# First mixer norm and first gate/up tiles in halves of 256 tokens, three bf16 pieces for the sums of 28 norms, four PSUM banks for one projection

**Profile.** How to read it: one execution, slowest core, us unless ns; L and a number is a source line. 1 busy time by engine, 2 the same in 40 slices (tenths; PEclk the granted TensorE clock), 3 DMA queues, 4 the chain that set the end, 5 groups by cost and what they waited for, 6 DMA issues and landing times.

```text
span 2412.7 us, 31189 instructions; the slowest of 8 cores (2394.5 to 2412.7 us)
## 1 busy us (share of the span) xinstructions
PE 2317.9 (96%) x12178; PEld 1076.0 (45%) x12412; DVE 1538.6 (64%) x2431; ACT 1146.6 (48%) x1792; POOL 218.4 (9%) x412
## 2 busy tenths in 40 slices
PE   5968999999999999999999999999999999999997
PEld 2433444444444444444444444444444444444444
DVE  4455758679837982746667735866993599355255
ACT  4556536445434553365354654644544264424034
POOL 1000110000100010000101000000000001010110
PEclk9988999999999999999999999999999999999998
DMA  9996876544545454567754476654444445466564
GB/s 214 206 189 121 167 139 137 99 83 71 84 70 83 71 83 70 83 122 162 133 109 83 81 169 127 139 107 78 69 80 71 77 69 92 69 107 141 92 97 111
DMA packets 112738, 262.60 MB, mean 109 GB/s; under 512 B 12112, under 2 KB 47184, under 8 KB 112592
## 3 DMA queue, kind: packets, MB, share of 16 engines
q0 software_dynamic: 58752, 192.18, 47.9%
q1 hardware_dynamic: 53840, 68.42, 10.1%
HBM read 422.29 MB, written 17.83 MB: 182 GB/s over the span
## 4 chain that ended last, share of the span: by engine, by line
PE 92%; DMA 2%; ACT 2%; DVE 2%; issue 1%; SPq 0%; POOL 0%; DVEq 0%; ACTq 0%
PE ps L970 92%; DMA sb_R<-x 1%; DMA ud<-sb_ust 1%; ACT sb_Y L756 1%; ACT sb_hT L756 0%; DVE sb_R L506 0%; ACT sb_xT L873 0%; DVE sb_R L518 0%; DVE sb_R L516 0%; ACT sb_xT L532 0%; ACT sb_sgF L616 0%; DVE sb_lnQ L434 0%; DVE sb_lnS L432 0%; DVE sb_hT L618 0%; ACT sb_vbt L681 0%
## 5 line engine op out<-in xcount | busy, mean ns | idle before, releaser
L970 PE MATMUL ps<-sb_xT,sb_wF 128*128 128x512 bf16 x5508 | 1229.5, 380 | 18.4 <-ACT sb_xT L532 10.7
L970 PEld LDWEIGHTS ps<-sb_xT,sb_wF 128*128 128x128 bf16 x5632 | 549.0, 98 | 682.9 <-issue 18.9
L970 PE MATMUL ps<-sb_hT,sb_wF 128*128 128x512 bf16 x2581 | 575.4, 379 | 3.6 <-issue 0.5
L618 DVE TENSOR_TENSOR sb_hT<-ps,sb_sgF 128x512 bf16<-128x512 f32 x352 | 242.6, 689 | 411.8 <-PE ps L970 390.7
L616 ACT ACTIVATE sb_sgF<-ps 128x512 f32<-128x512 f32 x352 | 209.7, 596 | 504.8 <-PE ps L970 502.1
L970 PEld LDWEIGHTS ps<-sb_hT,sb_wF 128*128 128x128 bf16 x2640 | 257.5, 98 | 314.1 <-issue 4.8
L425 ACT ACTIVATE sb_lnX<-sb_R 128x512 f32<-128x512 f32 (+1 forms) x231 | 140.6, 614 | 356.0 <-DVE sb_R L597 202.1
L597 DVE TENSOR_TENSOR sb_R<-sb_R,ps 128x512 f32<-128x512 f32 (+1 forms) x264 | 176.6, 669 | 182.6 <-PE ps L970 178.0
L970 PE MATMUL ps<-sb_xT,sb_wM 128*128 128x512 bf16 x992 | 232.2, 389 | 40.7 <-ACT sb_xT L873 24.2
L543 ACT ACTIVATE sb_R<-sb_R,sb_cst 128x512 f32<-128x512 f32 (+1 forms) x262 | 199.4, 793 | 10.1 <-DVE sb_R L518 5.5
L354 POOL DMA_DIRECT2D sb_wF<-wgu x198 | 104.7, 529 | 1080.7 <-PE ps L970 1080.7
(11 more groups left out here) (104 smaller groups left out, 1326.9 us busy)
## 6 DMA issues: line engine op xcount, KB each, us to landing
sb_wF<-wgu POOLq DMA_DIRECT2D x198, 512.0 KB, 5.5
sb_wF<-wd POOLq DMA_DIRECT2D x120, 352.0 KB, 4.5
sb_x<-ud SPq DMA_DIRECT2D x128, 287.5 KB, 6.7
sb_wM<-win POOLq DMA_DIRECT2D x32, 512.0 KB, 7.6
sb_wM<-wout POOLq DMA_DIRECT2D x32, 512.0 KB, 6.5
ud<-sb_ust SPq DMA_DIRECT2D x64, 144.0 KB, 6.5
sb_Y<-sb_Y SPq DMA_DIRECT2D x112, 64.0 KB, 3.6
y<-sb_R SPq DMA_DIRECT2D x12, 512.0 KB, 6.5
```

Source lines behind the costliest of these rows:

```text
L618: S.op("dve", lambda e: e.tensor_tensor(out=hT[:, jj, h * NT:(h + 1) * NT], in0=ps[:, bu, :], in1=sgF[:, i, :], op=ALU.mult), reads=[("PS" ...
L970: r = self.e.matmul(*a, **k)
```

**Starting point.**

| what | value |
|---|---|
| time, median of 3 (lowest to highest) | 2414.7 us (2412.09 to 2418.18) |
| profiled execution: own time, span of the slowest core | 2414.25 us, 2412.7 us |
| spans of the 8 cores | 2394.5 to 2412.7 us, mean clock 0.988 to 0.992 |
| busy PE / VectorE / ScalarE | 2317.9 (96%) / 1538.6 (64%) / 1146.6 us (48%) |
| chain that ended last | PE 92%; DMA, ScalarE, VectorE 2% each |
| window 100 to 180 us | PE busy 61.87 us, clock 0.91 |
| window 180 to 202 us | PE busy 11.40 us, VectorE 20.55 us, clock 0.68 |
| float32 matmuls of 512 columns on lnS and lnQ | 120 records |

**Computes.**

```python
for i in range(DEPTH):                       # DEPTH = 4
    j = i // N_MIXERS
    if i % N_MIXERS == 0:
        mix = conformer_conv(x, a_w_in[j], ..., a_w_out[j], a_b_out[j])
    else:
        mix = multiscale_pool(x, p_w[j], p_b[j], p_scale[j])
    x = layer_norm(alpha * x + mix, ln1_g[i], ln1_b[i])
    x = layer_norm(alpha * x + swiglu(x, ffn_w_gate[i], ffn_w_up[i], ffn_w_down[i]),
                   ln2_g[i], ln2_b[i])

def layer_norm(x, g, b):
    mu = mean(x); xc = x - mu; var = mean(xc * xc)
    return xc * rsqrt(var + 1e-5) * g + b

def swiglu(x, w_gate, w_up, w_down):
    return (silu(x @ w_gate) * (x @ w_up)) @ w_down
```

**Patch.** Four things are done. In 28 of the norms over 512 tokens the float32 sums are split into three bf16 pieces (high, middle, low), and each float32 matmul becomes three bf16 matmuls that add up in one bank; each split takes two ScalarE copies and two VectorE subtractions. The norm of the first mixer (layer 0, q = 0) subtracts, multiplies and writes out in two halves of 256 tokens, the first half boosted by 60. The first three gate/up tiles of the first feed-forward stage run by halves too, first half of all three, then second half. The output projection of the first quarter rotates through four PSUM banks in place of two.

```diff
+        onesb = sb("onesb", [128, 128], BF16)
 ...
         def RK(c, q, part=None):
-            if q < 3:
+            if q in (1, 2):
                 return [("R", c, q)]
             return [("R", c, q, p) for p in ((0, 1) if part is None else (part,))]
+
+        def XK(pr, k, h, part=None):
+            if (pr, h) != (0, 0):
+                return [("XT", pr, k, h)]
+            return [("XT", 0, k, 0, p) for p in ((0, 1) if part is None else (part,))]
 ...
+            S.op("dve", lambda e: e.memset(onesb[:], 1.0 / D), writes=[("OB",)], dur=0.2, boost=BOOST)
 ...
+        FIRST = 60.0
+
+        def pieces(t, tk):
+
+            i = flip("lnX")
+            p = lnX[:, i, :].bitcast(BF16)
+            hi, mid, lo = p[:, 0:NT], p[:, NT:NP], t.bitcast(BF16)[:, 0:NT]
+            S.op("act", lambda e: e.activation(out=hi, in_=t, func=AF.Copy), reads=tk, writes=[("LX", i)], dur=0.65)
+            S.op("dve", lambda e: e.tensor_tensor(out=t, in0=t, in1=hi, op=ALU.subtract),
+                 reads=tk + [("LX", i)], writes=tk, dur=DV)
+            S.op("act", lambda e: e.activation(out=mid, in_=t, func=AF.Copy), reads=tk, writes=[("LX", i)], dur=0.65)
+            S.op("dve", lambda e: e.tensor_tensor(out=lo, in0=t, in1=mid, op=ALU.subtract),
+                 reads=tk + [("LX", i)], writes=tk, dur=DV)
+            return (hi, mid, lo), ("LX", i)
 
-        def ln_finish(st, tiles, banks, out):
+        def ln_finish(st, tiles, banks, out, split=False, halves=None):
 ...
-            def mm(e):
-                e.matmul(ps[:, bm, 0:n], onesm, s_, start=True, stop=True)
-                return e.matmul(ps[:, bq, 0:n], onesm, q_, start=True, stop=True)
-            S.op("pe", mm, reads=sk + qk + [("C0",)], writes=[("PS", bm), ("PS", bq)], dur=1.75 * n / NT)
+            if split:
+                for t, tk, bk in ((s_, sk, bm), (q_, qk, bq)):
+                    three, pk = pieces(t, tk)
+
+                    def mm(e, three=three, bk=bk):
+                        ins = None
+                        for j in range(3):
+                            ins = e.matmul(ps[:, bk, :], onesb[:], three[j], start=(j == 0), stop=(j == 2))
+                        return ins
+                    S.op("pe", mm, reads=tk + [pk, ("OB",)], writes=[("PS", bk)], dur=3 * PE_MM)
+            else:
+                ...
 ...
+            if halves is not None:
+                for p in range(2):
+                    cs = slice(p * NH, (p + 1) * NH)
+                    S.boost += 8 * STEP + FIRST
+                    for c in range(8):
+                        z, zk = tiles[c][0][:, cs], RK(c, halves, p)
+                        for w, wk, op in ((s_, sk, ALU.subtract), (q_, qk, ALU.mult)):
+                            S.op("dve", lambda e, z=z, w=w, op=op, cs=cs: e.tensor_tensor(out=z, in0=z, in1=w[:, cs], op=op),
+                                 reads=zk + wk, writes=zk, dur=0.36)
+                        out(c, p)
+                        S.boost -= STEP
+                    S.boost -= FIRST
+                return
 ...
-            ln_finish(st, tiles, banks, ln2_out(q, L, part))
+            ln_finish(st, tiles, banks, ln2_out(q, L, part), L < DEPTH - 1 or q < 2)
 ...
-            def up(hf, jj, h, slot):
+            def up(hf, jj, h, slot, part=None):
 ...
-                    for jj in range(HJ):
+                    ahead = 3 if apart and hs == (0,) else 0
+                    slots = [ringF.get(("gu", pr, L, hf, jj)) for jj in range(ahead)]
+                    for part in range(2):
+                        for jj in range(ahead):
+                            up(hf, jj, 0, slots[jj], part)
+                            if part:
+                                ringF.load()
+                    for jj in range(ahead, HJ):
 ...
-        FREE = {"in": (0, 1), "cv": 2, "o": (2, 3), "ln": (2, 3), "st": 2, "st1": 2}
+        FREE = {"in": (0, 1), "cv": 2, "o": (0, 1, 2, 3), "ln": (2, 3), "st": 2, "st1": 2}
 ...
-                b = bk["o"][c % 2]
+                b = bk["o"][c % len(bk["o"])]
 ...
-            ln_finish(bk["st1"], tiles, bk["ln"], ln1_out(q, L))
+            ln_finish(bk["st1"], tiles, bk["ln"], ln1_out(q, L), L > 0 or q > 1, 0 if (q, L) == (0, 0) else None)
 ...
-            ln_finish(st, tiles, banks, ln1_out(q, L))
+            ln_finish(st, tiles, banks, ln1_out(q, L), True)
```

More of the change, by code:

```diff
@@ L481, in ln_finish, with mm @@
             n = width(st)
-            def mm(e):
-                e.matmul(ps[:, bm, 0:n], onesm, s_, start=True, stop=True)
-                return e.matmul(ps[:, bq, 0:n], onesm, q_, start=True, stop=True)
-            S.op("pe", mm, reads=sk + qk + [("C0",)], writes=[("PS", bm), ("PS", bq)], dur=1.75 * n / NT)
+            if split:
[8 more added lines that the diff above has]
+            else:
+                def mm(e):
+                    e.matmul(ps[:, bm, 0:n], onesm, s_, start=True, stop=True)
+                    return e.matmul(ps[:, bq, 0:n], onesm, q_, start=True, stop=True)
+                S.op("pe", mm, reads=sk + qk + [("C0",)], writes=[("PS", bm), ("PS", bq)], dur=1.75 * n / NT)
             i = flip("lnX")
@@ L528, in r_tiles, with to_xT @@
             return [(R[:, c, lo:hi], RK(c, q, part)) for c in range(8)]
-        def to_xT(c, q, g, b):
+        def to_xT(c, q, g, b, part=None):
             pr, h = divmod(q, 2)
-            S.op("act", lambda e: e.activation(out=xT[:, pr, c, h * NT:(h + 1) * NT], in_=rq(c, q),
+            lo, hi = span(q, part)
+            S.op("act", lambda e: e.activation(out=xT[:, pr, c, lo - pr * NP:hi - pr * NP], in_=R[:, c, lo:hi],
                                                func=AF.Identity, bias=b, scale=g),
-                 reads=RK(c, q) + [("C0",)], writes=[("XT", pr, c, h)], dur=0.86)
+                 reads=RK(c, q, part) + [("C0",)], writes=XK(pr, c, h, part), dur=0.86 if part is None else 0.5)
         def to_R(c, q, g, b, keys, part=None):
             lo, hi = span(q, part)
-            if part == 1 and c in (3, 7):
+            if q == 3 and part == 1 and c in (3, 7):
                 S.op("dve", lambda e: e.tensor_scalar(out=R[:, c, lo:hi], in0=R[:, c, lo:hi], scalar1=g, scalar2=b,
@@ L547, in ln1_out, with out @@
         def ln1_out(q, L):
-            def out(c):
-                to_xT(c, q, col("g1", 8 * L + c), col("b1", 8 * L + c))
-                to_R(c, q, col("ag1", 8 * L + c), col("ab1", 8 * L + c), [("CD", "ag1"), ("CD", "ab1")])
+            def out(c, part=None):
+                to_xT(c, q, col("g1", 8 * L + c), col("b1", 8 * L + c), part)
+                to_R(c, q, col("ag1", 8 * L + c), col("ab1", 8 * L + c), [("CD", "ag1"), ("CD", "ab1")], part)
             return out
@@ L599, in down @@
                      reads=[("PS", b)] + RK(c, q, part), writes=RK(c, q, part), dur=tt(n), boost=EVICT)
-            def up(hf, jj, h, slot):
+            def up(hf, jj, h, slot, part=None):
                 bg, bu = bank(), bank()
+                lo, hi = span(h, part)
+                n = hi - lo
+                fast = 1.0 if n == NT else 0.55
                 def mm(e, off, b):
@@ L606, in mm @@
                     for k in range(8):
-                        ins = e.matmul(ps[:, b, :], wF[:, slot, off + k * 128:off + (k + 1) * 128],
-                                       xT[:, pr, k, h * NT:(h + 1) * NT], start=(k == 0), stop=(k == 7))
+                        ins = e.matmul(ps[:, b, 0:n], wF[:, slot, off + k * 128:off + (k + 1) * 128],
+                                       xT[:, pr, k, lo:hi], start=(k == 0), stop=(k == 7))
                     return ins
-                xk = [("XT", pr, c, h) for c in range(8)]
+                xk = [i for c in range(8) for i in XK(pr, c, h, part)]
                 S.op("pe", lambda e: mm(e, 0, bg), reads=[("WF", slot)] + xk,
-                     writes=[("PS", bg), ("FSEQ",)], dur=8 * PE_MM)
+                     writes=[("PS", bg), ("FSEQ",)], dur=8 * PE_MM * fast)
                 S.op("pe", lambda e: mm(e, 1024, bu), reads=[("WF", slot)] + xk,
-                     writes=[("PS", bu), ("FSEQ",)], dur=8 * PE_MM)
+                     writes=[("PS", bu), ("FSEQ",)], dur=8 * PE_MM * fast)
                 i = flip("sgF")
-                S.op("act", lambda e: e.activation(out=sgF[:, i, :], in_=ps[:, bg, :], func=AF.Silu),
+                S.op("act", lambda e: e.activation(out=sgF[:, i, 0:n], in_=ps[:, bg, 0:n], func=AF.Silu),
                      reads=[("PS", bg)], writes=[("SG", i)], dur=0.65, table="silu", boost=EVICT)
-                S.op("dve", lambda e: e.tensor_tensor(out=hT[:, jj, h * NT:(h + 1) * NT], in0=ps[:, bu, :],
-                                                      in1=sgF[:, i, :], op=ALU.mult),
-                     reads=[("PS", bu), ("SG", i)], writes=[("HT", jj, h)], dur=DV, boost=EVICT)
+                S.op("dve", lambda e: e.tensor_tensor(out=hT[:, jj, lo:hi], in0=ps[:, bu, 0:n],
+                                                      in1=sgF[:, i, 0:n], op=ALU.mult),
```

(13 more changed lines are left out.)

**Estimate beforehand.** The prediction took TensorE to bound the kernel. From 2414.7 us it took 12 us for the pieces and 9 us for the start, giving about 2394 us, with a range of 2384 to 2408.

**Effect.** Change in run time: -0.23%.

| | before | after |
|---|---|---|
| time, median (lowest of the runs) | 2415.97 us (2411.27), 20 runs | 2411.94 us (2406.97), 20 runs |
| ratio after / before | | 0.9977, 95% interval 0.9969 to 0.9985 |
| profiled execution: own time, span of the slowest core | 2414.25 us, 2412.7 us | 2411.3 us, 2409.8 us |
| spans of the 8 cores | 2394.5 to 2412.7 us | 2392.3 to 2409.8 us |
| busy PE / VectorE / ScalarE | 2317.9 / 1538.6 / 1146.6 us | 2325.4 / 1603.3 / 1212.2 us |

The kernel became faster by 0.23%, some 5.5 us (3.6 to 7.5 us by the interval), where 21 us were forecast. The medians of the table, 4 us apart, take in executions in which one die ran at a lower clock, while every ratio in this document is formed without them. The median of before holds runs taken later than the table ahead of the prediction.

The account below looks back on a forecast made before the run.

Parts of the forecast that it names:

- 12 us off for the pieces: In 28 norms, six bf16 matmuls replace four float32 records: 1.30 us against 1.72, 0.42 us a norm, 12 us in all.
- 9 us for the start: Before and around the first gate tile: 3 us from the halves, 4 from the banks, 2 from the clock.
- TensorE bounds the kernel, so its work comes off whole: From 300 to 2380 us TensorE idles only some 6 of 2080 us, so work removed there shortens the end nearly whole.
- The splits cost nothing: At each norm the added VectorE and ScalarE operations, about 2.7 and 2.4 us, were charged nothing.
- the feared wait of 1 us at each of the 28 norms: Way to slower: late piece chain makes TensorE wait, costing 28 us against 12 gained, 2431 us; chance of slower 0.07.
- The halves bring 3 us, because half the tokens are ready sooner: At the first mixer norm, half the tokens ready about 3.5 us sooner, less 0.6 us for narrower matmuls: 3 us.
- The four banks bring 4 us: At the start, the last two projections skip eviction waits and their VectorE work may precede a delayed copy: 4 us.
- A shorter fall of the clock brings 2 us: Around the first gate tile, the clock, 0.68 from 180 to 202 us, falls for a shorter time: 2 us.

**Why the prediction was wrong.**

The prediction took 12 us off for the pieces and 9 us for the start. The kernel gained 0.23%, some 5.5 us. The main cause is that the start turned the other way: the halves alone (first mixer norm and first three gate and up tiles in halves of 256 tokens), put into the kernel before, made it slower by 0.21% (0.05 to 0.37%), some 5 us, while the three bf16 pieces alone gave 0.43%, some 10 us. The two add up to the measured gain. With the halves taken out of the changed kernel the gain was 0.36%, which agrees, though its interval overlaps that of the 0.23%. That the kernel became faster at all is due to the pieces alone.

- **TensorE bounds the kernel, so its work comes off whole.** Right. Six bf16 matmuls took 1.29 us where the float32 sums took 1.72 us, and from the first down matmul to the last sums the pieces alone saved 9.3 us.
- **The splits cost nothing.** Nearly right, and the feared wait of 1 us at each of the 28 norms did not come; the term of 12 us was too large by some 2.5 us. Two new waits for the last Silu product of a half stage, 0.52 and 1.38 us, are in every kernel with the pieces and not in the kernel before. Ahead of the longer one the sums of a norm, now with four copies and four subtractions before them, stood 4.8 us ahead of the down matmuls (1622.49 and 1627.24 us) where they had stood 19.0 us ahead (1602.23 and 1621.21 us), so that the norm's own work on ScalarE and VectorE, two table loads of 1.28 us with it, fell on the last tile that those matmuls need. Some 0.6 us are left that were not traced.
- **The halves bring 3 us, because half the tokens are ready sooner.** This step failed. The first gate matmul did come 3.8 us sooner, as the prediction said, but the prediction took that as time at the end. TensorE idled 8.5 us in place of 3.1 us between the first gate and the first down matmul (medians of eight cores), and it spent some 3 us more on the same matmuls there, at the lower clock. So the first down matmul came 5 us later after the first norm's sums, 142.1 in place of 137.1 us. Just behind it came a further wait of 1.5 us for a Silu product, which the kernels without halves did not have. With the gate and up tiles whole again and only the norm in halves, the first gate came 4.5 us later than in the changed kernel and the first down matmul at the same 142.3 us: the sooner gate bought nothing.
- **What was overlooked.** At that point VectorE and ScalarE serve two norms at once, that of the first quarter and that inside the second quarter's convolution, and the whole order of the start is planned anew from every change. The second quarter's inverse root ended 23 us after the first sums in place of 16: 1.6 us of this because the small VectorE operations of the halves take longer (11.6 us where whole ones took 9.9), the rest because ScalarE had the Silu operations of the halved tiles and the second half's writes in front of it. The projection behind it began 9 us later, and none of the 32 gate and up matmuls that had covered the second quarter's norm were left to cover it. TensorE waited 5.5 us there in place of 2.5, and 1.35 us more just before. When the boost was taken from the second half, that wait went and one of 10 us for the second half came: the time stayed at 0.9977 of before. When the second quarter's inverse root was made first, its projection came 5 us sooner and the first down matmul still at 142.6 us.
- **The four banks bring 4 us.** This failed too: pieces with four banks gave 0.9964 of before and pieces with two 0.9957. In six of eight cores of the changed kernel the last wait of those projections is for their weights and not for a bank (in the kernel before in four of eight), and on VectorE the copy that waits for a transfer (5.5 us on one core) still stood before their additions.
- **A shorter fall of the clock brings 2 us.** It took instead. Right behind the first gate the lower clock cost the same as before (some 2.6 us where it was 2.3, core 1), and after the longer wait for the second quarter 32 matmuls needed 8.0 to 10.0 us, at the full clock 7.1.

Shown by the times is that the halves lose some 5 us. Shown by the traces, one execution of eight cores for each kernel, is that the norm in halves brings the first down matmul 5 us later with or without the halved tiles, through waits of TensorE and the clock behind them. The wait for the second quarter follows from the time that its norm takes and the number of matmuls held back to cover it: 32, 16 and none of them go with waits of 2.5, 5.0 and 6.8 us, and on one core TensorE's work during that norm differs by just these matmuls. Open is why the planner holds fewer back, and how much of the loss is the order and how much the longer time of the small operations; an order that keeps the sooner gate and the 32 matmuls was not tried.

**What to carry to other kernels.**

Where an order is planned from a list, a local improvement can change the whole plan: follow the wait that you shorten to the next place where the same engine waits, and count what work is left to cover it. Before splitting an operation to start one consumer sooner, ask who else stands behind it on the same engine. Work taken off the engine that is busy 99% of a long stretch is the safer gain: here it gave 10 of 12 us.

**What the runs showed of the hardware.**

- The granted clock falls to the lower of its two levels (1.2 against 2.4 GHz) after surprisingly short waits, and not always. After a wait of 2.48 us, 24 matmuls took 5.35 us in seven of eight cores before (granted clock 1.00) and 7.04 us in the eighth (0.68 on average); in the kernel with pieces and four banks they took 7.04 us in three of eight, in the kernel with the pieces alone in six of eight. After the waits of 5.0 us in the two kernels with other orders of the halves, 24 took 6.7 to 8.3 us in all sixteen cores.
- The cores of one execution differ by 18 us, and that arises in the first 330 us. Before, core 3 had its first sums at 171.8 us and its first down matmul 136.7 us later, core 0 at 182.5 us and 144.1 us later. So they stood 18.1 us apart there, and their spans differ by 17.6 us. From the first down matmul to the end the eight cores took 2085.4 to 2088.1 us.
- A 256-wide matmul at the full clock takes half the time of a 512-wide one: in the kernel before, core 0, 33 of them run from 2382.43 to 2386.04 us, 0.109 us each against 0.216. So the 96 narrow matmuls cost TensorE some 0.1 us in all, where the prediction took 0.6.
- On VectorE and ScalarE halving a tile costs more. A subtraction or product in the first norm took 11.55 / 32 = 0.36 us for 256 tokens against 3.69 / 6 = 0.61 us for 512, and a write of xT on ScalarE 5.52 / 11 = 0.50 us against 5.15 / 7 = 0.74 us (core 1).
